# Latent norms in one stage, second expert choice and memory load in the query's stage, x stored in three parts

## The chip, the cores and the metric

The kernel runs on one core of a Trainium2 chip. The metric is the device time of one execution in microseconds (us); lower is better. All values are fp32.

## What is computed

Two blocks over one sequence of 512 tokens with 1024 features. The first block is a modulated mixer (an MLA attention branch and an RWKV branch) and a mixture of experts; the second has a mixer of three attentions (one of them over a memory of 256 rows) and a mixture of experts again. What matters here:

```python
def mla_branch(q_a, kv_a, ...):               # latents of 256 and 128 features
    q  = rms_norm(q_a, q_a_norm) @ w_uq
    kv = rms_norm(kv_a, kv_a_norm) @ w_ukv
    ...
def peer_ffn(h, w_query, sub_keys1, sub_keys2, expert_down, expert_up):
    ...                                       # per token and head: top 16 of 16384 experts
    u = jnp.take(expert_down, idx_blk, axis=0)
    act = jax.nn.gelu(jnp.einsum('bpd,bphkd->bphk', h_blk, u))
    vv = jnp.take(expert_up, idx_blk, axis=0)
    return jnp.einsum('bphk,bphkd->bpd', g_blk * act, vv)
def second_block(x, mem, ...):
    ...
    mn = rmsnorm(mem, mem_norm_g[l])
    mk, mv = jnp.split(mn @ w_mem_kv[l], 2, axis=-1)
    ...
    x = x + merged @ w_out[l]
    x = x + peer_ffn_2(rmsnorm(x, norm2_g[l]), ...)
```

With 8 heads of 16 experts, each token reads 128 rows of 8 KB (both halves of an expert), twice: 1 GB in all.

## The kernel before

x and h lie transposed in SBUF: features on the 128 partitions in 8 chunks, the 512 tokens (4 tiles of 128) along the row. The program is a sequence of stages. Each is one `nc.Block()`: every engine has its own instruction list in it, engines wait for each other by semaphores, and at its end all five meet at a barrier. When a stage's `Room` closes, POOL clears its semaphores one by one (line 77).

**The gather** (`Gather`, lines 199 to 318) runs beside most stages from the middle of the program on. Its unit is a beat, of which there are 1024: one expert for each of the 128 tokens of a tile. POOL issues an indirect DMA that brings 128 rows of 8 KB (1 MB) into one of 8 buffers (line 232); VectorE makes the dot product (line 298); ScalarE bends it and makes a diagonal of weights (lines 271, 278); TensorE adds the weighted rows in PSUM (line 252). A buffer is free for the next gather when TensorE has used it (`added`). Before a tile's first gather POOL waits for `chosen`, which VectorE raises when the tile's expert indices are written. At a tile's end the sums are turned and added to x (line 314), and `moved` rises by 2. Tiles 0 to 3 belong to the first block, 4 to 7 to the second, two tiles for each half of the tokens. `shared_out` deals a range of beats to the stages (`Beats`), and within a stage to its pieces of work; no table or planner sets the order.

**The places that the change touches**, in order of time:

1. `norm_stage` "nq" and "nk" (line 408) norm the two latents, one stage each; then `mla_heads_stage` (line 638) loads its weights and small tables and TensorE and VectorE wait for all six (`loaded`, 96).
2. `query_stage` "c0" (line 1514) projects the queries of all tokens, 16 chunks, and chooses the experts of tile 0, in 21 pieces on VectorE (`Choice.piece`). `choose_stage` "c1" (line 1474) loads keys and iota again and chooses those of tile 1, beside the first 58 beats.
3. `memory_stages` (line 1825): a stage of its own loads the memory into h's first half ("meml"), then come norm, projection, head norm and turning; a stage of its own ("mems") stores the result to DRAM. `choose_stage` "c23" then chooses for tiles 2 and 3.
4. `drain_stage` (line 1616) runs the last beats, 812 to 1033, alone. After it a stage of its own stores x (line 2020):

```python
sp.dma_start(out.rearrange("(c p) t -> p c t", p=P), xT[:]).then_inc(stored, 16)
sp.wait_ge(stored, 16)
```

Of the kernel before, what the change touches and what calls it, by code (L numbers as in the profile page):

```python
# [8 lines left out]
I32 = mybir.dt.int32  # L9
ALU = mybir.AluOpType  # L10
ACT = mybir.ActivationFunctionType
# [626 lines left out]
def mla_heads_stage(nc, k, z, g, cq, ckv, w_uq_in, w_ukv_in, qT, kT, v_tp, spare):  # L638

    with ExitStack() as stack:  # L640
        r = Room(nc, stack, "mlah")
        w_uq, w_ukv = r.sb("w_uq", [P, 2, MH * QH]), r.sb("w_ukv", [P, MH * (NOPE + VH)])
        gq, gk = r.sb("gq", [P, QH]), r.sb("gk", [P, QH])
        pos_i, pos = r.sb("pos_i", [P, TT], I32), r.sb("pos", [P, TT])
        freq = r.sb("freq", [P, 16])
# [8 lines left out]
        loaded, made, taken, sums, roots, heads, turned, turned_used, reduced, sines, chain = r.sem(  # L654
            "loaded", "made", "taken", "sums", "roots", "heads", "turned", "turned_used", "reduced", "sines", "chain")
# [5 lines left out]
        with nc.Block() as block:  # L661
            @block.sync
            def _(sp):
                sp.dma_start(w_uq[:], w_uq_in.rearrange("(c p) n -> p c n", p=P)).then_inc(loaded, 16)
                sp.dma_start(w_ukv[:], w_ukv_in).then_inc(loaded, 16)
                sp.dma_start(gq[:], g["q_norm"].to_broadcast([P, QH])).then_inc(loaded, 16)
                sp.dma_start(gk[:], g["k_norm"].to_broadcast([P, QH])).then_inc(loaded, 16)
                sp.dma_start(pos_i[:], g["positions"]).then_inc(loaded, 16)
                sp.dma_start(freq[:], g["inv_freq"].to_broadcast([P, 16])).then_inc(loaded, 16)

            @block.tensor
            def _(pe):
                pe.wait_ge(loaded, 96)
# [32 lines left out]
            def _(dve):  # L706
                link = Chain(dve, chain)
                dve.wait_ge(loaded, 96)
# [765 lines left out]
def choose_stage(nc, name, k, g, gather, qT, keys_in, keys_of, tiles, beats):  # L1474

    beats = beats.over(PIECES * len(tiles))
    with ExitStack() as stack:
        r = Room(nc, stack, name)
        choice = Choice(r, g, gather, qT, keys_in, keys_of)
        with nc.Block() as block:  # L1480
# [4 lines left out]
            @block.sync  # L1485
            def _(sp):
                choice.load(sp)

# [25 lines left out]
def query_stage(nc, name, k, g, gather, w_dram, hT, qT, tokens, keys_in, keys_of, tiles, rows, beats, later, first):  # L1514
# [7 lines left out]
    with ExitStack() as stack:  # L1522
# [7 lines left out]
        halves = [(t, at, u) for t, at in rows for u in range(2)]  # L1530
        assert len(halves) <= chunks
        with nc.Block() as block:  # L1532
# [83 lines left out]
def drain_stage(nc, gather, beats):  # L1616

    beats = beats.over(1)
    with nc.Block() as block:  # L1619
# [205 lines left out]
def memory_stages(nc, k, ins, cols, hT, kept_in_dram, beats, first_tile):  # L1825

    with ExitStack() as memory:
        a = Room(nc, memory, "mem")
        mT = hT[:, :, 0:NMEM]
        mkv, mv = hT[:, :, NMEM:2 * NMEM], a.sb("mv", [P, 4, 2, P])  # L1830
        load_stage(nc, "meml", [(mT, ins["memT"].rearrange("(c p) t -> p c t", p=P))])
        norm_stage(nc, "mn", k, mT, DC, D, cols("mem_norm_g_2"), mT, tokens=NMEM, beats=beats["mn"],
                   fetch=lambda sp: first_tile.fetch(sp, ins["w_mem_kv"]))
        project_beside_stage(nc, "mp", ins["w_mem_kv"], mT, DC, DC, mkv, NMEM, beats["mp"], first_tile)
        head_norm_stage(nc, "mh", ins["row_pick"], [(mkv[:, i, :], cols("mem_k_g"), GD, 1.0, mkv[:, i, :]) for i in range(4)],
                        tokens=NMEM, beats=beats["mh"])
        turn_stage(nc, "mt", k, [(tiles_of(mkv[:, 4 + i, :]), mv[:, i]) for i in range(4)], beats=beats["mt"])
        load_stage(nc, "mems", [(kept_in_dram[:, 0:4, :], mkv[:, 0:4, :]), (kept_in_dram[:, 4:8, :], mv[:].rearrange("p h j n -> p h (j n)"))])
# [82 lines left out]
def experts_and_second_mixer(nc, r, k, ins, cols, xT, hT, mod, first_tile):  # L1921
# [14 lines left out]
    memory_stages(nc, k, ins, cols, hT, memory, beats, first_tile)  # L1936
    choose_stage(nc, "c23", k, ins, gather, qT, ins["keys1"], keys_of_first, [at(2), at(3)], beats["choose"])
# [11 lines left out]
    drain_stage(nc, gather, Beats(gather, ends[1] + 48, BEATS))  # L1949
# [13 lines left out]
def build(nc, ins, where, out):  # L1963
    with ExitStack() as whole:
# [14 lines left out]
        with ExitStack() as mixer:  # L1979
# [5 lines left out]
            with ExitStack() as mla:  # L1985
                a = Room(nc, mla, "mla")
                qT, kT, v_tp = a.sb("qT", [QH, MH, S]), a.sb("kT", [QH, MH, S]), a.sb("v", [P, TT, MH, VH])
                norm_stage(nc, "nq", k, z[:, Z_QA:Z_KV], 2, 256, cols("q_a_norm"), z[:, Z_QA:Z_KV])
                norm_stage(nc, "nk", k, z[:, Z_KV:Z_R], 1, 128, cols("kv_a_norm"), z[:, Z_KV:Z_R])
# [138 lines left out]
```

## Time and profile before

| | |
|---|---|
| median of 3 runs | 4500.26 us (4499.76 to 4500.54) |
| profiled execution, its own time | 4515.62 us |
| its span, first to last instruction | 4513.5 us, 46438 instructions |
| busy: TensorE / VectorE / ScalarE / POOL | 71% / 56% / 19% / 25% |
| DMA | 1247.09 MB, mean 276 GB/s; the gather's queue 59.8% of 16 engines' span |
| mean granted TensorE clock | 0.799 |

A profiled execution is slower than the plain runs; shares and places are read from it, times are compared between plain runs. Busy shares are averages over stages with different limits. A timeline row gives start and duration in us, engine, line, operation, tiles out <- in, shapes, and in brackets how long the engine had been idle and what ended that. SPq is the queue of the engine that issues plain DMAs.

### The profile page before, as it was taken

The numbers are of one execution on the slowest core, as the hardware profiler recorded it, in microseconds if no ns is written. First come the engines' busy times: TensorE is split into PE (matmuls) and PEld (weight loads), VectorE is DVE, ScalarE is ACT, GpSimd is POOL, SyncE is SP. The second block draws the span as 40 slices with busy tenths as digits, with TensorE's granted clock in tenths as the row PEclk, the third lists the DMA queues.
The fourth block names the chain that finished last, engine by engine and source line by source line (L and its number), as shares of the span: only waits on it lengthen the run. The fifth ranks groups of instructions, "written<-read, shape, count | busy, mean of one in ns | idle before, by whom it ended". The sixth has DMA issues, their size and how long they took to land. (4 is left out here: it accounts for less than half of the span.)

```text
span 4513.5 us, 46438 instructions
## 1 busy us (share of the span) xinstructions
PE 3223.3 (71%) x16422; PEld 1618.5 (36%) x16422; DVE 2525.7 (56%) x6260; ACT 856.0 (19%) x2361; POOL 1147.0 (25%) x1028
## 2 busy tenths in 40 slices
PE   4966489786656556596868886686868977656666
PEld 3843388353122111252335552352335542111111
DVE  5547765434744577644744448644644548845554
ACT  1113100110111111113612011112621111111111
POOL 0000000000433344332323324231222324434443
PEclk9988688898768777796789987796889987766666
DMA  4510000111989899896879989685779989999998
GB/s 170 186 59 3 3 1 1 63 61 63 413 336 372 317 418 415 341 401 237 300 269 360 353 309 404 250 364 212 265 268 382 343 314 412 398 377 420 416 420 357
DMA packets 201940, 1247.09 MB, mean 276 GB/s; under 512 B 24620, under 2 KB 29100, under 8 KB 67252
## 3 DMA queue, kind: packets, MB, share of 16 engines
q0 software_dynamic: 147456, 1073.81, 59.8%
q1 hardware_dynamic: 53752, 170.43, 10.4%
q8 instruction: 125, 2.05, 0.2%
q14 instruction: 95, 0.78, 0.0%
q10 hardware_dynamic: 512, 0.03, 0.0%
HBM read 1239.68 MB, written 4.46 MB: 276 GB/s over the span
## 5 line engine op out<-in xcount | busy, mean ns | idle before, releaser
L232 POOL DMA_INDIRECT held_pair<-in_experts,held_expert x1024 | 1146.7, 1120 | 3336.3 <-PE held_acc L252 2115.2
L252 PE MATMUL held_acc<-held_pair,held_diag 64*64 64x512 f32 x8192 | 1420.5, 793 | 605.5 <-ACT held_diag L278 558.7
L298 DVE CUSTOM_DVE_ANT_0 held_pair<-held_pair,held_hrow 128x1024 f32<-128x1024 f32 x1024 | 1247.4, 1223 | 789.3 <-DMA held_pair<-in_experts,held_expert 717.1
L252 PEld LDWEIGHTS held_acc<-held_pair,held_diag 64*64 64x64 f32 x8192 | 275.5, 159 | 1476.1 <-ACT held_diag L278 1244.0
L278 ACT ACTIVATE held_diag<-held_bands,held_weight 128x64 f32<-128x64 f32 x1024 | 347.7, 340 | 1434.1 <-DVE held_weight L293 1425.1
L271 ACT ACTIVATE held_bent<-held_dot 128x2 f32<-128x2 f32 x512 | 104.0, 203 | 777.1 <-DVE held_dot L298 702.3
L1557 PE MATMUL c_ps<-held_hT,c_w 128*128 128x256 f32 (+1 forms) x480 | 146.2, 458 | 0.0
L617 PE MATMUL pgh_ps<-held_hT,pgh_w 128*128 128x256 f32 x608 | 141.0, 385 | 0.0
L617 PE MATMUL p2h_ps<-held_hT,p2h_w 128*128 128x256 f32 x576 | 133.9, 386 | 0.0
L1601 DVE COPY held_room<-c_ps 128x256 f32<-128x256 f32 (+1 forms) x48 | 24.7, 514 | 187.6 <-PE c_ps L1557 187.6
L617 PEld LDWEIGHTS pgh_ps<-held_hT,pgh_w 128*128 128x128 f32 x608 | 112.4, 190 | 41.3 <-issue 27.6
L531 PE MATMUL p_ps<-p_hhi,p_whi 128*128 128x512 f32 x272 | 107.6, 396 | 21.7 <-DVE p_wlo L550 21.7
L617 PEld LDWEIGHTS p2h_ps<-held_hT,p2h_w 128*128 128x128 f32 x576 | 106.5, 190 | 42.3 <-issue 29.2
L1557 PE MATMUL c_ps<-held_hT,held_first_tile 128*128 128x256 f32 (+1 forms) x288 | 97.0, 496 | 32.2 <-PEq L416 32.2
L293 DVE TENSOR_TENSOR held_weight<-held_bent,held_gate 128x2 f32<-128x2 f32 x512 | 79.9, 156 | 62.2 <-ACT held_bent L271 34.1
L1557 PEld LDWEIGHTS c_ps<-held_hT,c_w 128*128 128x128 f32 x480 | 90.1, 192 | 58.4 <-issue 50.7
L533 PE MATMUL p_ps<-p_hhi,p_wlo 128*128 128x512 f32 x272 | 106.6, 392 | 0.0
L532 PE MATMUL p_ps<-p_hlo,p_whi 128*128 128x512 f32 x272 | 106.6, 392 | 0.0
L1399 PE MATMUL c_scores<-c_keys,held_room 128*128 128x128 f32 x256 | 54.3, 348 | 61.4 <-DMA c_iota<-in_iota 52.8
L1339 PE MATMUL mg2h_ps<-held_hT,mg2h_w 128*128 128x256 f32 x256 | 66.9, 413 | 29.0 <-DMA mg2h_w<-in_w_fox_o 29.0
L1557 PEld LDWEIGHTS c_ps<-held_hT,held_first_tile 128*128 128x128 f32 x288 | 59.8, 213 | 72.2 <-issue 65.6
L271 ACT ACT_TABLE_LOAD x63 | 80.8, 1283 | 19.0 <-PEq L1532 17.9
(472 smaller groups left out, 3924.6 us busy)
## 6 DMA issues: line engine op xcount, KB each, us to landing
pgh_w<-in_w_in SPq DMA_DIRECT2D x38, 512.0 KB, 7.8
p2h_w<-in_w_in SPq DMA_DIRECT2D x36, 512.0 KB, 7.8
p_raw<-in_w_in SPq DMA_DIRECT2D x34, 512.0 KB, 3.7
p_w_ada<-in_w_ada SPq DMA_DIRECT2D x16, 1024.0 KB, 6.3
held_pair<-in_experts,held_expert POOLq DMA_INDIRECT x1024, 10.4
held_first_tile<-in_w_in SPq DMA_DIRECT2D x20, 512.0 KB, 8.0
c_w<-in_w_peer_q SPq DMA_DIRECT2D x20, 512.0 KB, 6.8
ada_w<-in_w_ada SPq DMA_DIRECT2D x4, 2048.0 KB, 10.6
```

What stands on the lines that cost most here:

```text
L232: pool.indirect_dma_start(self.pair[m % BUFS][:], None, self.layers[t // TT][0], bass.IndirectOffsetOnAxis(ap=self.expert[:, t % TT, s:s + ...
L252: last = pe.matmul(self.sum_of(i)[to * BAND:(to + 1) * BAND], diag[band, :], up[band, turn * WIDE:(turn + 1) * WIDE], start=s == 0, stop=s ...
L271: act.activation(self.bent[:, t % 2, at], self.dot[:, t % 2, at], self.layers[t // TT][1]).then_inc(self.bent_made, 1)
L278: act.activation(self.diag[m % DIAGS][:], self.k.bands[:], ACT.Copy, scale=self.weight[:, t % 2, s:s + 1]).then_inc(self.diag_made, 1)
L293: dve.tensor_tensor(self.weight[:, t % 2, at], self.bent[:, t % 2, at], self.gate[:, t % TT, at], ALU.mult).then_inc(self.weighed, 1)
L298: ins = dve.tensor_tensor_reduce(down, down, self.hrow[:, t % TT, :], 1.0, 0.0, ALU.mult, ALU.add, self.dot[:, t % 2, s:s + 1])
L531: pe.matmul(out, hi, hhi[:, c, :], start=c == 0, stop=False)
L532: pe.matmul(out, hi, hlo[:, c, :], start=False, stop=False)
L533: last = pe.matmul(out, lo, hhi[:, c, :], start=False, stop=c == kc - 1)
L617: last = pe.matmul(ps[n % 4][:, 0:tokens], w[n % WEIGHT_TILES][:, c, :], act_in[:, c, :], start=c == 0, stop=c == kc - 1)
L1339: last = pe.matmul(ps[n % 5][:, 0:tokens], w[i][m % 2][:, c, :], o[:, c, :], start=c == 0, stop=c == kc - 1)
L1557: last = pe.matmul(ps[n % 2][:, 0:tokens], w[n % W][:, c, :], hT[:, c, :], start=c == 0, stop=c == DC - 1)
```

## The change

1. `latent_norms_stage` takes the place of "nq" and "nk". Its SP issues the six loads of the heads, into tiles held outside; `mla_heads_stage` waits for the same landings (`landed`).
2. "c0" now gets tiles 0 and 1 and the beats that "c1" had; "c1" is gone. After the last chunk (`made`) and the last turned piece of h (`h_turned`), its SP loads the memory; "meml" is gone.
3. "mems" is gone: the third choice's SP stores the memory behind its keys and iota. The tile `mv` is held until that stage's end.
4. `drain_stage` stores x in three parts as `moved` reaches 12, 14 and 16: 256, 128 and 128 tokens, in runs of 1 KB and 512 bytes. The last stage is gone.

```diff
+def latent_norms_stage(nc, k, jobs, loads, landed):
...
+            @block.sync
+            def _(sp):
+                for dst, src in loads:
+                    sp.dma_start(dst, src).then_inc(landed, 16)
...
+            @block.vector
+            def _(dve):
+                link = Chain(dve, chain)
+                for j, (_, width, _) in enumerate(jobs):
+                    dve.wait_ge(ss_ready, j + 1)
+                    dve.tensor_scalar(mean[:, j], ss[j][:], 1.0 / width, EPS, ALU.mult, ALU.add).then_inc(mean_ready, 1)
+                for j, (src, _, gain) in enumerate(jobs):
+                    dve.wait_ge(root_ready, j + 1)
+                    link(dve.reciprocal(rstd[:, j], mean[:, j]))
+                    for c in range(src.shape[1]):
+                        dve.scalar_tensor_tensor(src[:, c, :], src[:, c, :], gain[:, c:c + 1], rstd[:, j], ALU.mult, ALU.mult)
...
@@ choose_stage
                 choice.load(sp)
+                for dst, src in saves:
+                    sp.dma_start(dst, src).then_inc(saved, 16)
+                sp.wait_ge(saved, 16 * len(saves))
@@ query_stage
+                if load:
+                    sp.wait_ge(made, chunks)
+                    sp.wait_ge(h_turned, len(halves))
+                    sp.dma_start(*load).then_inc(reloaded, 16)
+                    sp.wait_ge(reloaded, 16)
@@ drain_stage
+            sides = [(slice(0, HTILES * P), 2 * (TILES - HTILES)), (slice(HTILES * P, (TT - 1) * P), 2 * (TILES - 1)), (slice((TT - 1) * P, S), 2 * TILES)]
+            for tokens, moved in sides:
+                sp.wait_ge(gather.moved, moved)
+                sp.dma_start(out.rearrange("(c p) t -> p c t", p=P)[:, :, tokens], gather.xT[:, :, tokens]).then_inc(stored, 16)
+            sp.wait_ge(stored, 16 * len(sides))
@@ experts_and_second_mixer
-    query_stage(nc, "c0", k, ins, gather, ins["w_query"], hT, qT, S, ins["keys1"], keys_of_first, [at(0)], [at(t) for t in range(TT)], Beats(), Beats(), first_tile)
     beats = shared_out(gather, 0, half_done, {"choose1": 62, "mn": 8, "mp": 50, "mh": 12, "mt": 4, "choose": 144})
-    choose_stage(nc, "c1", k, ins, gather, qT, ins["keys1"], keys_of_first, [at(1)], beats["choose1"])
+    query_stage(nc, "c0", k, ins, gather, ins["w_query"], hT, qT, S, ins["keys1"], keys_of_first, [at(0), at(1)], [at(t) for t in range(TT)],
+                Beats(), beats["choose1"], first_tile, load=(memory_halves(hT)[0], ins["memT"].rearrange("(c p) t -> p c t", p=P)))
```

How the instructions stand now, at three places (UNCONDITIONAL_BRANCH is an engine's step into or out of a stage).

**VectorE at the latent norms** (nq, nk and nl are the norm stages, mix_z holds the latents, mlah and latent the heads' tiles). Before:

```order
L445 UNCONDITIONAL_BRANCH
L450 TENSOR_SCALAR nq_mean<-nq_ss 128x512
L452 RECIPROCAL nq_rstd<-nq_root 128x512
L454 SCALAR_TENSOR_TENSOR mix_z<-mix_z,held_columns,nq_rstd 128x512 x2
L416 UNCONDITIONAL_BRANCH
L445 UNCONDITIONAL_BRANCH
L450 TENSOR_SCALAR nk_mean<-nk_ss 128x512
L452 RECIPROCAL nk_rstd<-nk_root 128x512
L454 SCALAR_TENSOR_TENSOR mix_z<-mix_z,held_columns,nk_rstd 128x512
L416 UNCONDITIONAL_BRANCH
L705 UNCONDITIONAL_BRANCH
L709 TENSOR_SCALAR mlah_gq<-mlah_gq 128x96
```

And now:

```order
L674 UNCONDITIONAL_BRANCH
L679 TENSOR_SCALAR nl_mean<-nl_ss 128x512 x2
L682 RECIPROCAL nl_rstd<-nl_mean 128x512
L684 SCALAR_TENSOR_TENSOR mix_z<-mix_z,held_columns,nl_rstd 128x512 x2
L682 RECIPROCAL nl_rstd<-nl_mean 128x512
L684 SCALAR_TENSOR_TENSOR mix_z<-mix_z,held_columns,nl_rstd 128x512
L646 UNCONDITIONAL_BRANCH
L743 UNCONDITIONAL_BRANCH
L747 TENSOR_SCALAR latent_gq<-latent_gq 128x96
```

The work is the same; both means stand ahead of the first reciprocal, and one stage change is gone.

**SP from the query's last weights to the norm of the memory** (c is the choice and the query, first_tile the first weights of the next stage). Before:

```order
L1543 DMA held_first_tile<-in_w_query 128x1024
L1532 UNCONDITIONAL_BRANCH
L1485 UNCONDITIONAL_BRANCH
L1387 DMA c_keys<-in_keys 128x256
L1388 DMA c_iota<-in_iota 128x16
L1480 UNCONDITIONAL_BRANCH
L114 UNCONDITIONAL_BRANCH
L117 DMA held_hT<-in_memT 128x8x256
L113 UNCONDITIONAL_BRANCH
L417 UNCONDITIONAL_BRANCH
L195 DMA held_first_tile<-in_w_mem_kv 128x1024
```

And now:

```order
L1586 DMA held_first_tile<-in_w_query 128x1024
L1592 DMA held_hT<-in_memT 128x8x256
L1575 UNCONDITIONAL_BRANCH
L417 UNCONDITIONAL_BRANCH
L195 DMA held_first_tile<-in_w_mem_kv 128x1024
```

Two stages and the second load of keys and iota are gone; the memory's load stands behind the query's weights.

**SP from the turning of the memory to the third choice.** Before:

```order
L1656 UNCONDITIONAL_BRANCH
L114 UNCONDITIONAL_BRANCH
L117 DMA memory_scratch<-held_hT 128x4x256
L117 DMA memory_scratch<-mem_mv 128x1024
L113 UNCONDITIONAL_BRANCH
L1485 UNCONDITIONAL_BRANCH
L1387 DMA c_keys<-in_keys 128x256
L1388 DMA c_iota<-in_iota 128x16
L1480 UNCONDITIONAL_BRANCH
```

And now:

```order
L1714 UNCONDITIONAL_BRANCH
L1524 UNCONDITIONAL_BRANCH
L1425 DMA c_keys<-in_keys 128x256
L1426 DMA c_iota<-in_iota 128x16
L1528 DMA memory_scratch<-held_hT 128x4x256
L1528 DMA memory_scratch<-mem_mv 128x1024
L1519 UNCONDITIONAL_BRANCH
```

The two stores have moved behind keys and iota, into the choice's stage.

## Rows read from the trace of the kernel before

**Rows 1.** Windows of three gather stages: columns in its first line

```profile
core 0: us, PE busy (x) PEld busy (x) DVE busy (x) ACT busy (x) POOL busy (x), PEclk, DMA share, GB/s
...
1117.00:1271.00 154.00, 88.45 (x464) 21.73 (x464) 117.23 (x361) 25.58 (x87) 72.78 (x62) 0.70 0.99 406
...
1527.00:1900.00 373.00, 221.54 (x1203) 58.27 (x1202) 275.16 (x824) 68.75 (x231) 159.90 (x138) 0.76 0.96 390
...
3966.00:4495.00 529.00, 364.82 (x1712) 60.19 (x1704) 269.76 (x533) 84.24 (x318) 217.96 (x208) 0.65 1.00 413
```

**Rows 2.** Timeline, latent norms to first heads product: start us, us, engine, line

```profile
275.93 1.98 PE L440 MATMUL nq_ss<-nq_sq,held_ones 128*128 128x512 f32 x4 [1.79 <-ACT nq_sq L429]
...
277.95 0.69 DVE L450 TENSOR_SCALAR nq_mean<-nq_ss 128x512 f32<-128x512 f32 x1 [2.99 <-PE nq_ss L440]
...
279.34 3.35 DVE L452 RECIPROCAL nq_rstd<-nq_root 128x512 f32<-128x512 f32 x1 [0.69 <-ACT nq_root L432]
...
282.73 1.41 DVE L454 SCALAR_TENSOR_TENSOR mix_z<-mix_z,held_columns,nq_rstd 128x512 f32<-128x512 f32 x2
...
291.99 0.75 DVE L454 SCALAR_TENSOR_TENSOR mix_z<-mix_z,held_columns,nk_rstd 128x512 f32<-128x512 f32 x1
...
293.00 0.38 SPq L664 DMA_DIRECT2D mlah_w_uq<-in_w_uq  x1
...
300.66 5.10 PE L680 MATMUL mlah_ps<-mlah_w_uq,mix_z 128*128 128x384 f32 x8 [13.48 <-DMA mlah_freq<-in_inv_freq]
...
310.19 2.85 PE L680 MATMUL mlah_ps<-mlah_w_uq,mix_z 128*128 128x384 f32 x8 [2.61 <-DVE mlah_kr L731]
```

**Rows 3.** Timeline, seam between query and second choice

```profile
1115.74 0.29 DVE L1471 SCALAR_TENSOR_TENSOR held_expert<-c_found 128x128 uint32<-128x128 f32 x1
...
1118.25 1.07 POOL L232 DMA_INDIRECT held_pair<-in_experts,held_expert  x1 [1117.79 <-SPq L1480]
...
1120.86 0.50 DVE L1409 MAX8 c_v<-c_scores 128x8 f32<-128x128 f32 x2 [4.82 <-PE c_scores L1399]
...
1124.60 1.25 DVE L298 CUSTOM_DVE_ANT_0 held_pair<-held_pair,held_hrow 128x1024 f32<-128x1024 f32 x1 [1.28 <-DMA held_pair<-in_experts,held_expert]
```

**Rows 4.** Timeline, SP at the load of the memory

```profile
1282.44 0.38 SPq L117 DMA_DIRECT2D held_hT<-in_memT  x1
...
1288.19 0.33 SPq L195 DMA_DIRECT2D held_first_tile<-in_w_mem_kv  x1
```

**Rows 5.** DMA queues, window 1282:1288: packets, MB, share of 16 engines

```profile
q1 hardware_dynamic: 1040, 1.05, 51.2%
```

**Rows 6.** Timeline, store of the memory and start of third choice

```profile
1516.73 0.40 SPq L117 DMA_DIRECT2D memory_scratch<-held_hT  x1
...
1523.06 0.33 SPq L1387 DMA_DIRECT2D c_keys<-in_keys  x1
...
1529.71 0.94 POOL L232 DMA_INDIRECT held_pair<-in_experts,held_expert  x1 [21.84 <-PE held_acc L252]
```

**Rows 7.** Timeline, end of the program

```profile
4503.69 0.76 DVE L314 TENSOR_TENSOR held_xT<-held_turn,held_xT 128x256 f32<-128x256 f32 x2 [0.81 <-PE held_turn L262]
...
4504.72 0.40 SPq L2020 DMA_DIRECT2D out_xT<-held_xT  x1
```

**Rows 8.** DMA issues: engine, op, count, KB each, median us to landing

```profile
out_xT<-held_xT SPq DMA_DIRECT2D x1, 2048.0 KB, 7.1
...
memory_scratch<-held_hT SPq DMA_DIRECT2D x1, 512.0 KB, 4.0
```

**Rows 9.** DMA queues, window 4504:4514, the store of x

```profile
q1 hardware_dynamic: 1040, 2.10, 56.0%
```

**Rows 10.** DMA queues, window 534:541, pieces of 512 bytes

```profile
q1 hardware_dynamic: 800, 0.36, 18.5%
```

**Rows 11.** Timeline, PE's first products in the drain stage

```profile
3965.43 4.55 PE L252 MATMUL held_acc<-held_pair,held_diag 64*64 64x512 f32 x20 [16.93 <-PEq L1532]
```

**Rows 12.** DMA, window 3960:3970: GB/s in 40 slices of 0.25 us

```profile
GB/s 0 0 0 0 0 0 0 0 0 0 0 0 0 0 0 0 0 0 0 0 0 0 0 0 0 0 0 0 0 0 0 0 0 0 33 0 0 164 328 33
```

More of the change, by code:

```diff
@@ L635, with _ @@
 WEIGHT_TILES = 5
-def mla_heads_stage(nc, k, z, g, cq, ckv, w_uq_in, w_ukv_in, qT, kT, v_tp, spare):
+def latent_norms_stage(nc, k, jobs, loads, landed):
+    with ExitStack() as stack:
+        r = Room(nc, stack, "nl")
+        whole = sum(src.shape[1] for src, _, _ in jobs)
+        sq, mean, rstd = r.sb("sq", [P, whole, S]), r.sb("mean", [P, 2, S]), r.sb("rstd", [P, 2, S])
+        ss = [r.ps(f"ss{u}") for u in range(2)]
+        sq_ready, ss_ready, mean_ready, root_ready, chain = r.sem("sq_ready", "ss_ready", "mean_ready", "root_ready", "chain")
+        with nc.Block() as block:
+            @block.sync
+            def _(sp):
+                for dst, src in loads:
+                    sp.dma_start(dst, src).then_inc(landed, 16)
+            @block.scalar
+            def _(act):
+                at = 0
+                for src, _, _ in jobs:
+                    for c in range(src.shape[1]):
+                        act.activation(sq[:, at, :], src[:, c, :], ACT.Square).then_inc(sq_ready, 1)
+                        at += 1
+                for j in range(2):
+                    act.wait_ge(mean_ready, j + 1)
+                    act.activation(mean[:, j], mean[:, j], ACT.Sqrt).then_inc(root_ready, 1)
+            @block.tensor
+            def _(pe):
+                at = 0
+                for j, (src, _, _) in enumerate(jobs):
+                    n = src.shape[1]
+                    for c in range(n):
+                        pe.wait_ge(sq_ready, at + 1)
+                        last = pe.matmul(ss[j][:], k.ones[:], sq[:, at, :], start=c == 0, stop=c == n - 1)
+                        at += 1
+                    last.then_inc(ss_ready, 1)
+            @block.vector
[7 more added lines that the diff above has]
+                    link(dve.reciprocal(rstd[:, j], mean[:, j]))
+                    for c in range(src.shape[1]):
+                        dve.scalar_tensor_tensor(src[:, c, :], src[:, c, :], gain[:, c:c + 1], rstd[:, j], ALU.mult, ALU.mult)
@@ L1511, in _, with query_stage @@
                         beats.dve(dve, PIECES * j + i)
-def query_stage(nc, name, k, g, gather, w_dram, hT, qT, tokens, keys_in, keys_of, tiles, rows, beats, later, first):
+def query_stage(nc, name, k, g, gather, w_dram, hT, qT, tokens, keys_in, keys_of, tiles, rows, beats, later, first, load=None):
     chunks = 2 * PH
@@ L1613, in _, with drain_stage @@
                         later.dve(dve, PIECES * (j - 1) + i)
-def drain_stage(nc, gather, beats):
+def drain_stage(nc, gather, beats, out):
     beats = beats.over(1)
-    with nc.Block() as block:
+    with ExitStack() as stack, nc.Block() as block:
+        stored = Room(nc, stack, "drain").sem("stored")
+        @block.sync
+        def _(sp):
+            sides = [(slice(0, HTILES * P), 2 * (TILES - HTILES)), (slice(HTILES * P, (TT - 1) * P), 2 * (TILES - 1)), (slice((TT - 1) * P, S), 2 * TILES)]
[3 more added lines that the diff above has]
+            sp.wait_ge(stored, 16 * len(sides))
         @block.gpsimd
@@ L1948, in experts_and_second_mixer @@
                     beats["choose"], later, first_tile)
-    drain_stage(nc, gather, Beats(gather, ends[1] + 48, BEATS))
+    drain_stage(nc, gather, Beats(gather, ends[1] + 48, BEATS), out)
 def y_of(t):
```

82 lines of the change are left out of this document (38 added, 44 removed).

## The prediction, made before the change was run

> **What bounds the kernel now.** I read three things in this order. First the busy times of the gather's stages [rows 1]: in the stage of the second choice, in that of the third and in the drain stage the 16 DMA engines are busy for 0.99, 0.96 and 1.00 of the time at 390 to 413 GB/s. VectorE, the busiest engine after TensorE, has 117 of 154 us and 275 of 373 us. So inside a gather stage the transfers of the expert rows set the pace, and an edit there is worth what it does to the DMA engines. The reader should also see what such a stage can't give: nothing between its ends gets shorter if an instruction of VectorE or ScalarE leaves it. Second come the seams, where the stages meet, in the timeline [rows 2 to 4, 6]: there nothing computes, nothing is gathered, and one load, store or hand-over ends the pause. Time taken out of a seam has no cover and comes back whole, unless the next stage starts with another wait. Third comes the end [rows 7, 8]: one 2 MB store that nothing covers. All parts of the change sit at seams or at the end, so I price them one by one.
>
> **A, the latent norms.** Before, the first stage runs mean, root, reciprocal, two products, then the second stage the same for one chunk, and only then the heads' six loads are issued: first at 293.00, and the first product and VectorE's first operation start at 300.66 [rows 2]. These 7.7 us hold nothing but the loads. Now the loads are issued where the first norm starts, ahead of its first product at 275.93. Issue to last landing took 300.66 - 293.00 = 7.7 us, so they land by 283.6, ahead of VectorE's last product. What is then late is VectorE itself. Its row of the merged stage, from the row of the first norm: the sums of the first two chunks end at 277.9 (275.93 + 1.98); those of the third take half of 1.98, to 278.9. The first mean runs 277.95 to 278.64; the second waits for the third chunk and ends at 278.9 + 0.69, about 279.65; both means stand ahead of the first reciprocal, which thus starts 0.3 us later than at 279.34. Then 3.35 + 1.41 + 3.35 + 0.75 with short gaps: 288.6. From the last product to the next stage's first issue is 0.26 (292.74 to 293.00), so the heads start at 288.9 instead of 300.66: **11.8 us**. Bounds: TensorE's granted clock is low at 300.66, where a token tile's eight products take 5.10 us, and high at 310.19, where they take 2.85 [rows 2]. VectorE waits for these products, so two passes that fall into the lower level cost 4.5 us, and one that leaves it gives 2.3: 7.3 to 14.1. I take the same clocks as before, since TensorE again idles about 10 us ahead of the heads (13.5 before).
>
> **B, the second choice in the query's stage.** The last expert index is written at 1115.74 + 0.29 = 1116.03, and the first gather is issued at 1118.25 [rows 3]: POOL clears 13 semaphores and changes block between them. Now POOL already waits in the same block, and I estimate 0.3 us to its issue: **1.9 us**. VectorE also no longer waits 4.82 us for keys and scores (to 1120.86), but that is hidden: its first gather operation waits for the first pair, which lands 6 us after the issue (1124.60), and the stage is full of transfers from there [rows 1]. If VectorE set the pace instead, it would be worth 4.8; if POOL's wait costs as much as the seam, 0. SP's queue now also holds the load of the memory, behind the last weights; nothing stands behind it but the stage's end, which is over 100 us later. It is finished long before the first gather, since VectorE's choice of the first tile still lies between.
>
> **C, the load of the memory.** From its issue at 1282.44 to the next stage's first issue at 1288.19 are **5.7 us** [rows 4]. The pause ahead of 1282.44 stays, since the stage ends with gathers in flight as before. The load itself, 1.05 MB at 51.2% of 6 us, or 3.1 us of all engines [rows 5], moves to where the query's last chunks are done and the DMA engines idle. I allow 5.2 to 5.7.
>
> **D, the store of the memory.** From its first issue at 1516.73 to the keys' issue at 1523.06 are **6.3 us** [rows 6]. The stores now stand in SP's queue behind keys and iota, so the scores wait for nothing new. The next stage's first refill by POOL came 6.65 us after the keys' issue (1529.71). By C's row the two stores need 3.1 us of the engines, so they are through before that refill. If that cover is gone, they push the gather back by as much: 3.2 to 6.3.
>
> **E, the store of x.** The last part is a quarter of it, in pieces of 512 bytes. The whole store took 56.0% of 10 us, or 5.6 us, of all engines [rows 9]; pieces of 512 bytes, with a few smaller, took 18.5% of 7 us for 0.36 MB [rows 10], which is 1.9 us for 0.52 MB. So it lands 7.1 - 5.6 + 1.9 = 3.4 us after its issue instead of 7.1 [rows 8]: +3.7. At worst it takes the 4.0 of a store of 512 KB. The stage change from 4504.45 to 4504.72 goes [rows 7]: +0.2. Against it: the third quarter is stored beside the gather, where DMA is busy 1.00 [rows 1], so its 1.9 us are paid in full (at worst 4.0). The first half goes out as the drain stage starts, 3965.4 [rows 11]; the gather's bytes come back at 3968.5 and flow from 3969.3 [rows 12]. With 1.5 us ahead of the bytes (7.1 - 5.6) and 3.1 of transfer the half ends at about 3970, so I charge 0.4 (at worst 3.1). **1.6 us**, between -3.8 and 3.9.
>
> Of this step a rule speaks against the change. The Trainium skill, page DMA: Bandwidth & Descriptors, section Anatomy of one DMA, gives each transfer a fixed cost of about 2.0 us plus its bytes at 436 GB/s. By it the 2 MB store takes an estimated 6.8 us, and the trace's 7.1 agrees; three stores pay two fixed costs more, and if both were exposed, the sum below would be 4.0 us smaller. In the drain stage many gathers are in flight at once, so I charge bytes and not latency.
>
> **Sum.** 11.8 + 1.9 + 5.7 + 6.3 + 1.6 = 27.3 us. The profiled execution took 4515.62 us with a span of 4513.5, some 15 us above the median of the runs, 4500.26; the stretches priced here are short and I take them over as they are. **4500.3 - 27.3 = 4473.0 us.** About 0.2%, or 9 us, is what a measurement of this kernel can tell from no change.
>
> **The rivals.**
> 1. *The gather takes back what the seams give.* The stages that follow B, D and E are full of transfers [rows 1], and the moved stores add to them: B 0, D 3.2, E -3.8, so 11.8 + 0 + 5.7 + 3.2 - 3.8 = 16.9 and 4483.4 us. For it speaks the share of 0.96 to 1.00; against it the idle stretches in which the stores would run [rows 6, 12]. Chance 0.08.
> 2. *TensorE's clock in the heads.* A falls to 7.3, so 22.8 and 4477.5 us. For it speaks that both levels occur in four passes [rows 2]; against it that the pause ahead has nearly its old length. Chance 0.07.
> 3. *Slower: the drain stage's stores hold up the gather.* 212 gathers run there in 529 us [rows 1], 2.5 us each, with no slack. Parts A to D and the shorter last store give 11.8 + 1.9 + 5.7 + 6.3 + 3.9 = 29.6; it decides the sign by 9 us once the two early stores cost 38.6 us, 0.18 us on each gather. At 0.2 us each, 42 us, the time is 4512.7. For it: writes in pieces of 512 bytes to 1 KB beside reads are not seen at this place. Against it: alone, such pieces move 0.36 MB in 1.3 us [rows 10], and 1.5 MB in 38.6 us would be seven times slower. Chance 0.03.
> 4. *The change does not do what it says at C and D*: the pauses grow by what the moved transfers took, because the stages' ends and not the transfers set them. With C and D at 0, E at -3.8 and B at 0 it gives 8.0 and 4492.3, within the bound. SP's issue right behind each pause [rows 4, 6] speaks against it. Chance 0.02.
>
> **How the numbers follow.** My forecast has 0.80. All low ends together give 7.3 + 0 + 5.2 + 3.2 - 3.8 = 11.9 (4488.4), all high ends 14.1 + 4.8 + 5.7 + 6.3 + 3.9 = 34.8 (4465.5). The low ends hardly fall together; the two largest, A by 4.5 and D by 3.1, do so at 19.7, which is 4480.6. The range 4466 to 4481 holds this and rival 2 and leaves out rival 1 and the others, with a little of the forecast. Faster: 0.80 + 0.08 + 0.07 = 0.95; same 0.02; slower 0.03.
>
> **What would show it.** A: the heads' first product about 12 us earlier, waiting for VectorE's last product and no longer for a load. B: the first gather less than 0.5 us behind the last index. C: SP goes from the choice's end straight to the weights of the memory. D: keys issued first behind that seam, and the first refill within 7 us of them. E: a last store of 512 KB that lands in 3 to 4 us, and a drain stage at most 3 us longer. I am wrong if the span loses less than 20 us, and first where the first refill of D, or the drain stage, comes later than here.

## The result, and the profile after

The changed kernel took 4463.21 us, median of five runs (4448.04 to 4470.42), against 4500.54 of five runs of the kernel before: ratio 0.9914 (0.9888 to 0.994). That is 0.9% faster, and the interval (95%) stays clear of no change: 37 us instead of the forecast 27.3, 2.8 us below the low end of the range. The profiled execution took 4451.28 us (span 4449.5, mean granted clock 0.805; before 4513.5 and 0.799). It lies 12 us below the median of its kernel, where that of the kernel before lay 15 us above; so a profiled execution is not slower as such, as was said ahead of the prediction, and of the 64 us between the two spans some 27 are the luck of which executions were profiled.

First the rows that answer to those of before. The timeline of the merged norms up to the heads' first products [rows 2], and the same view of the second choice [rows 3], the memory's load [rows 4], its store [rows 6] and the end [rows 7]:

```profile
275.83 0.38 SPq L650 DMA_DIRECT2D latent_w_uq<-in_w_uq  x1
...
276.55 2.84 PE L670 MATMUL nl_ss<-nl_sq,held_ones 128*128 128x512 f32 x6 [1.79 <-ACT nl_sq L657]
...
279.43 0.69 DVE L679 TENSOR_SCALAR nl_mean<-nl_ss 128x512 f32<-128x512 f32 x1 [0.17 <-PE nl_ss L670]
280.03 3.34 DVE L682 RECIPROCAL nl_rstd<-nl_mean 128x512 f32<-128x512 f32 x1
...
288.12 0.75 DVE L684 SCALAR_TENSOR_TENSOR mix_z<-mix_z,held_columns,nl_rstd 128x512 f32<-128x512 f32 x1
...
289.18 4.41 PE L718 MATMUL mlah_ps<-latent_w_uq,mix_z 128*128 128x384 f32 x8 [9.79 <-PEq L646]
...
1062.66 0.38 SPq L1592 DMA_DIRECT2D held_hT<-in_memT  x1
...
1093.23 0.29 DVE L1509 SCALAR_TENSOR_TENSOR held_expert<-c_found 128x128 uint32<-128x128 f32 x1
1093.56 0.50 DVE L1447 MAX8 c_v<-c_scores 128x8 f32<-128x128 f32 x2
...
1093.81 1.08 POOL L232 DMA_INDIRECT held_pair<-in_experts,held_expert  x1 [1093.35 <-DVE held_expert L1509]
...
1257.24 0.33 SPq L195 DMA_DIRECT2D held_first_tile<-in_w_mem_kv  x1
...
1257.73 4.63 PE L440 MATMUL mn_ss<-mn_sq,held_ones 128*128 128x256 f32 x11 [14.49 <-ACT mn_sq L429]
...
1483.82 0.36 SPq L1425 DMA_DIRECT2D c_keys<-in_keys  x1
...
1484.69 0.43 SPq L1528 DMA_DIRECT2D memory_scratch<-held_hT  x1
...
1491.44 0.94 POOL L232 DMA_INDIRECT held_pair<-in_experts,held_expert  x1 [16.59 <-PE held_acc L252]
...
3905.57 6.96 PE L252 MATMUL held_acc<-held_pair,held_diag 64*64 64x512 f32 x40 [16.92 <-PEq L1575]
...
4443.80 0.76 DVE L314 TENSOR_TENSOR held_xT<-held_turn,held_xT 128x256 f32<-128x256 f32 x2 [0.81 <-PE held_turn L262]
...
4444.58 0.37 SPq L1675 DMA_DIRECT2D out_xT<-held_xT  x1
```

The heads' first product no longer waits for a load but for the stage change behind VectorE's last product (288.12 + 0.75), and starts at 289.18 instead of 300.66. The first gather stands 0.29 us behind the last index. SP goes straight to the weights of the memory. The keys are issued ahead of the stores.

The DMA issues (KB each, median us to landing) [rows 8], the last of these lines being that of the window 4444:4449 alone, and a window in the drain stage, as long as that of before, with the columns of [rows 1]:

```profile
out_xT<-held_xT SPq DMA_DIRECT2D x1, 1024.0 KB, 4.5
out_xT<-held_xT SPq DMA_DIRECT2D x2, 512.0 KB, 13.4
...
out_xT<-held_xT SPq DMA_DIRECT2D x1, 512.0 KB, 3.2
```

```profile
3906.00:4435.00 529.00, 361.34 (x1712) 60.07 (x1704) 269.01 (x533) 84.23 (x318) 220.45 (x208) 0.66 1.01 416
```

The drain stage works as before. From its first product to the last store's issue it takes 4444.58 - 3905.57 = 539.0 us, where before it took 539.3.

So every seam gave about its price. That is 28 of the 64 us by which the spans differ; the rest lies where the change has no edit. The larger part of the rest is in the second block: from its mixer's first product to the end the traces take 2628.3 us before and 2602.5 after, 25.8 us, of which the end's store explains some 4. That stretch takes anything from 2597 to 2630 us in the traces of this case, and 2614 to 2628 in the four kernels that have no edit in it, so nothing is read from it. A smaller part, 7.5 us, comes back in trace after trace, and the experiments follow it: the solve of the RWKV state (`rwkv_solve_stage`, TensorE and VectorE alone). Its first product starts at 540.6 before and at 525.4 after, and the stage takes 256.1 and 248.6 us. Nearly the same window over each solve (columns as above), before and after:

```profile
540.00:796.00 256.00, 227.35 (x1984) 212.58 (x1984) 157.44 (x275) 0.00 (x0) 0.00 (x0) 0.87 0.00 1
```

```profile
525.00:773.00 248.00, 219.93 (x1984) 205.79 (x1984) 157.13 (x275) 0.00 (x0) 0.00 (x0) 0.90 0.00 1
```

The same 1984 products and VectorE's same 157 us; only the granted clock differs, 0.87 and 0.90, and TensorE's busy time with it. The solve takes the four token tiles (its chunks) one after the other, each in 27 steps of products. The place is seen in the timeline of the second chunk's last steps (25 and 26, its output and its state; "end products" below), first before, then after:

```profile
649.05 1.09 PE L1160 MATMUL rsolve_bank<-rsolve_A3T,rsolve_MdT 128*64 128x128 f32 x16 [0.78 <-DVE rsolve_MdT L1215]
...
651.63 0.66 PE L1160 MATMUL rsolve_bank<-rsolve_MdT,rsolve_A3T 128*128 128x64 f32 x4 [1.03 <-DVE rsolve_Pa L1217]
...
655.26 1.11 PE L1160 MATMUL rsolve_bank<-rsolve_MdT,rsolve_A3T 128*128 128x64 f32 x4
```

```profile
631.10 1.09 PE L1198 MATMUL rsolve_bank<-rsolve_A3T,rsolve_MdT 128*64 128x128 f32 x16 [0.78 <-DVE rsolve_MdT L1253]
...
633.68 0.66 PE L1198 MATMUL rsolve_bank<-rsolve_MdT,rsolve_A3T 128*128 128x64 f32 x4 [1.03 <-DVE rsolve_Pa L1255]
...
636.49 0.66 PE L1198 MATMUL rsolve_bank<-rsolve_MdT,rsolve_A3T 128*128 128x64 f32 x4
```

Same waits, 0.78 and 1.03 us, as in all four chunks of both kernels. Behind them the third batch of the same products takes 1.11 us before and 0.66 after: TensorE has the lower of its two levels (1.2 GHz) there before, the higher (2.4 GHz) after; the granted clock is 0.50 in the window 654:656 before and 1.00 in 635:637 after. The last two chunks have it low in both kernels.

### The profile page after: what moved, and what is told of

It is laid out like the page before. It is cut to its first block and busy times, and to the rows that moved or that the text cites. A ratio compares the mean times of both kernels' runs of the same rounds, so it can differ in the third digit from the quotient of the medians.

```text
span 4449.5 us, 46374 instructions
## 1 busy us (share of the span) xinstructions
PE 3185.9 (72%) x16422; PEld 1600.7 (36%) x16422; DVE 2525.2 (57%) x6260; ACT 855.1 (19%) x2361; POOL 1156.4 (26%) x1028
## 3 DMA queue, kind: packets, MB, share of 16 engines
q8 instruction: 125, 2.05, 0.2%
## 5 line engine op out<-in xcount | busy, mean ns | idle before, releaser
L298 DVE DVE_READ_ACCUMULATOR2_ANT held_dot<- 128x1 f32 x1024 | 84.1, 82 | 0.0
```

The costliest lines, as they stand in the source:

```text
L298: ins = dve.tensor_tensor_reduce(down, down, self.hrow[:, t % TT, :], 1.0, 0.0, ALU.mult, ALU.add, self.dot[:, t % 2, s:s + 1])
```

## The experiments

Every kernel was compared with runs of the kernel before in the same set on the same chip: 35 of them for the first four rows, 33 for the next four and 17 for the last four. It ran 12 times itself, but after_warm 10 times, after_third and after_both 6, after_fill 5. "Heads" and "solve" are the start of the heads' first product and the length of the solve in us, in the one trace of each kernel. Below, differences of means are given beside the ratios of the table, since the two differ by up to 5 us.

| run | ratio (95%) | median, lowest to highest us | heads | solve |
|---|---|---|---|---|
| a_only | 0.9973 (0.9957 to 0.999) | 4482.5, 4469.2 to 4493.1 | 289.8 | 248.6 |
| memory_only | 0.9976 (0.996 to 0.9992) | 4482.6, 4474.3 to 4498.0 | 300.1 | 256.1 |
| e_only | 1.0004 (0.9987 to 1.0021) | 4492.3, 4484.5 to 4510.8 | 302.1 | 256.1 |
| after_no_a | 0.9962 (0.9944 to 0.998) | 4478.9, 4466.5 to 4491.7 | 300.6 | 256.1 |
| after_again | 0.9939 (0.992 to 0.9957) | 4471.6, 4463.7 to 4484.1 | 290.3 | 248.6 |
| after_pad20 | 0.999 (0.9972 to 1.0009) | 4496.5, 4489.2 to 4506.1 | 304.5 | 255.9 |
| after_pad8 | 0.9948 (0.9928 to 0.9968) | 4478.6, 4467.1 to 4488.7 | 296.5 | 250.1 |
| after_warm | 0.994 (0.9921 to 0.996) | 4472.3, 4463.4 to 4482.5 | 289.0 | 255.9 |
| after_third | 0.9942 (0.9923 to 0.996) | 4470.5, 4458.3 to 4477.9 | 289.8 | 243.9 |
| before_fill | 0.9973 (0.9954 to 0.9991) | 4484.1, 4465.3 to 4498.8 | 299.9 | 240.7 |
| after_fill | 0.9887 (0.9867 to 0.9907) | 4450.2, 4443.4 to 4451.7 | 290.2 | 234.5 |
| after_both | 0.9904 (0.9879 to 0.9929) | 4458.0, 4441.1 to 4469.6 | 288.0 | 236.0 |

**The parts by themselves.** a_only is the kernel before with this edit and what it calls:

```diff
-                norm_stage(nc, "nq", k, z[:, Z_QA:Z_KV], 2, 256, cols("q_a_norm"), z[:, Z_QA:Z_KV])
-                norm_stage(nc, "nk", k, z[:, Z_KV:Z_R], 1, 128, cols("kv_a_norm"), z[:, Z_KV:Z_R])
+                    latent_norms_stage(nc, k, [(latents[0], 256, cols("q_a_norm")), (latents[1], 128, cols("kv_a_norm"))], loads, landed)
```

> Kernel before with the latent norms alone in one stage. Theory (the named terms add, and the rest of the gain is TensorE's granted clock in stages that the change doesn't touch, where low stretches move with the time at which a stage starts): the heads start 11 to 12 us earlier, and the total is 4500.5 - 11.5 = 4489.0 plus whatever the solve and the second mixer give or take by their clock, 4474 to 4496, with a spread from run to run that is wider than the 6 us of the kernel before; a solve that is shorter than 256.1 us shows fewer stretches at the lower clock in it, instruction for instruction the same otherwise. Rival (a part of the change is worth more than priced): the total falls by 11.5 plus the same surplus in every run, the surplus sitting in the latent norms or the heads; the solve stays at 256 us.

Mean 4483.1 against 4497.0: 13.9 us, within the theory's values (12.2 by the ratio). The solve is 248.6 us with nothing else changed, so A alone moves it: in the traces without added products or pads it takes 256.1 us four times with the old norms, and 248.6, 248.6, 248.6 and 243.9 with the merged ones.

memory_only (the kernel before with B, C and D) and e_only (with the stores of x):

```diff
-    choose_stage(nc, "c1", k, ins, gather, qT, ins["keys1"], keys_of_first, [at(1)], beats["choose1"])
...
+                Beats(), beats["choose1"], first_tile, load=(memory_halves(hT)[0], ins["memT"].rearrange("(c p) t -> p c t", p=P)))
```

```diff
+            for tokens, moved in sides:
+                sp.wait_ge(gather.moved, moved)
+                sp.dma_start(out.rearrange("(c p) t -> p c t", p=P)[:, :, tokens], gather.xT[:, :, tokens]).then_inc(stored, 16)
```

> Kernel before with the second choice in the query's stage, the memory's load there and its stores in the third choice (B, C and D), and nothing else. Nothing ahead of the query's stage is touched, so by the theory everything up to its start takes what it took before, a solve near 256 us included; the gain in the seams is 1.9 + 5.7 + 6.3 - 1.0 = 12.9 us, the total 4487.6, and the second mixer's halves may differ by a few us with their clock: 4478 to 4494. Rival (B, C and D are worth more than priced, since the gather runs fuller from then on): 4465 to 4477, the surplus in the gather's own stages (the third choice, the drain).

> Kernel before with x stored in three parts in the drain stage, and nothing else. Theory: only the drain stage and the end change, 4 us: 4496.5, in runs that spread as little as those of the kernel before (under 6 us), 4493 to 4499. Rival (the parts cost or give something in the drain beyond the end): the drain stage differs from 539.3 us by over 2 us, or the total is below 4492 or above 4500.

memory_only: mean 4483.9, 13.1 us (10.8 by the ratio) where the seams had been priced at 12.9, and the solve untouched. e_only: mean 4495.5, 1.5 us; its interval holds 4 us as well as nothing. Both rivals fall. The expected narrow spread fell too: e_only's runs reach over 26 us, and the 35 runs of the kernel before, which had looked as narrow as 0.8 us in three, over 36.5 (4478.96 to 4515.48). The longer runs have the lower granted clock, by and large (0.807 in the shortest, 0.796 to 0.799 in the three longest). The difference of means of 35 and 12 runs, with standard deviations of 6 to 9 us, carries a standard error of some 2.5 us.

after_no_a is the changed kernel with A's edit taken back.

> Changed kernel without the merged latent norms (B, C, D and E stay). Theory: the named terms give 12.9 + 4 = 16.9 us, so 4483.6, and since nothing ahead of the query's stage is touched, the stages up to there take what they took before (a solve near 256 us): 4474 to 4490. Rival (the surplus belongs to B, C, D or E): 4463.2 + 11.5 = 4474.7 or less, with a solve of 256 us.

Mean 4479.0, 18.0 us (17.1 by the ratio), solve 256.1. The single parts' 13.1 + 1.5 = 14.6 make it 4482.4. The rival asked for 4474.7 or less; the mean lies 4.3 us above it, twice the mean's own standard error, which speaks against it.

**The changed kernel again**, twice, unchanged (after_again, after_third).

> The changed kernel once more, with more runs. The 35 runs of the kernel before reach from 4479 to 4515 us, mean 4497.0, and go with the mean granted clock (0.796 to 0.807); the five runs of the changed kernel had a mean clock of 0.8048 against 0.8021 there. Theory (the forecast's 27.3 us are about the whole effect, and the first five runs drew a high clock): mean 4466 to 4471, as 4497.0 less the single parts' 13.9, 13.1 and 1.5 makes 4468.5, with runs from about 4450 to 4485. Rival (the solve that is 7.5 us shorter in every trace with A comes on top of the priced terms for good): 4497.0 - 27.3 - 7.5 = 4462, mean 4458 to 4464. In both the solve is 248.6 us in the trace.

> The changed kernel a third time. 12 runs on another chip gave a ratio of 0.9939 (0.992 to 0.9957) against 33 runs of the kernel before, which is 27.4 us of 4500.5. Theory (the forecast's 27.3 us are the effect, and the first five runs drew high): ratio 0.992 to 0.996. Rival (a surplus of 7.5 us for good, 34.8 us in all): 0.9923 or less. The solve takes 248.6 us again.

The mean of after_again, 4473.4, lies above both expectations, but the kernel before moves from set to set as well: its mean is 4504.4 in the 33 runs of this set and 4495.8 in the 17 of the next, on the same chip. So the comparison within a set counts. 0.9939 and 0.9942 of 4500.26 are 4472.8 (4464.3 to 4480.9) and 4474.2 us (4465.6 to 4482.3); the differences of means are 31.0 and 26.1 us. The theory's 0.992 to 0.996 holds. The rival's 0.9923 stands at the edge of both intervals, so they speak against it and do not shut it out. The first five runs had a mean clock of 0.8048; the kernel before had 0.8021 in its 35. The expected solve of 248.6 us held in one trace only: after_third shows 243.9 at a clock of 0.92, with the lower level left in one chunk's end products.

**Is it the norms or the time at which things start?** after_pad20, and after_pad8 with 8 in place of 20:

```diff
+                    pad_stage(nc, 20)
                     latent_norms_stage(nc, k, [(latents[0], 256, cols("q_a_norm")), (latents[1], 128, cols("kv_a_norm"))], loads, landed)
```

> Changed kernel with a stage of 20 chained fills on VectorE (128x512, some 11 us in all) right ahead of the latent norms, so that the heads and the solve start where they did before the change, but by merged norms. Theory (the solve's low stretches depend on when it starts): the solve takes 256.1 us again, the prepare stage some 2 us more; mean 4468.5 + 11 + 7.5 = 4487 if all of it reaches the end, 4479 to 4490. Rival (the shorter solve comes from the merged norms themselves): the solve stays at 248.6, mean 4468.5 + 11 = 4479.5 or less.

> Changed kernel with a stage of 8 chained fills on VectorE (some 4.5 us) right ahead of the latent norms. It tells at what start the solve changes: by the theory it is either 248.6 or 256.1 (a whole low stretch more or less), with nothing in between beyond 1 us, and the mean is 4468.5 + 4.5 = 4473, or 4480.5 with the longer solve. Rival (the shorter solve comes from the merged norms themselves): 248.6 and 4473.

A fill took 0.66 us from start to start, so the pads are 13 and 5 us. With 20 the heads start 14.2 us later than in after_again, and the solve is back at 255.9 us, with the merged norms in place: the rival falls. The ratio goes from 0.9939 to 0.999, or 23 us; in the traces it is 14.2 ahead of the heads, 7.3 in the solve and 3.0 in the two stages that prepare and turn its inputs (94.9 instead of 91.9). With 8 the solve takes 250.1, 1.5 us off the steps that were expected.

after_warm:

```diff
+                for _ in range(12):
+                    pe.matmul(idle[:], k.ones[:], sq[:, 0, :], start=True, stop=True)
```

> Changed kernel with 12 more products of TensorE in the latent norms' stage (ones by squares, into a bank that nobody reads), so that TensorE doesn't idle for the 9.8 us ahead of the heads. By the prediction's bounds of A a pass that leaves the lower level gives 2.3 us: the first tile's eight products take 2.85 us instead of 4.4, the granted clock of the heads' first 5 us rises from 0.66 to 1.00, and the heads' stage is 1.5 to 4.5 us shorter than 77.9. If the heads' shift decides the solve again, it is 248.6 or 256.1. Total: 4464 to 4468 if only the heads gain, 4472 if the solve is lengthened. Rival (the clock doesn't follow TensorE's work at this distance): granted clock and stage as they were.

The timeline of the heads' first products:

```profile
289.04 2.82 PE L721 MATMUL mlah_ps<-latent_w_uq,mix_z 128*128 128x384 f32 x8 [0.30 <-PEq L647]
```

With TensorE at work up to 0.30 us before, they take 2.82 us instead of 4.41, and the heads' stage 76.5 instead of 77.9. And yet nothing is won (0.994): the two stages that prepare and turn are 3.1 us longer and the solve takes 255.9 us, with a start within 0.1 us of after_again's, which had 248.6. So the start alone doesn't decide. That it is what TensorE did ahead is likely but rests on one trace.

**Taking the lower level away.** before_fill and after_fill give TensorE products in the solve's waits, into a PSUM bank that the next step overwrites:

```diff
+                            if step in (23, 25):
+                                pe.matmul(bank[n % 8][:, 0:2 * P], k.ones[:], bT[:, 0, 0:2], start=True, stop=True)
...
+                            if step == 5 and hf == 0:
+                                pe.wait_ge(taken, n - 7)
+                                for _ in range(3):
+                                    pe.matmul(bank[n % 8][:], k.ones[:], bT[:, 0], start=True, stop=True)
```

> Kernel before, and in the solve TensorE gets products into a bank that the next step starts anew, where it waits for VectorE: three of 512 columns ahead of step 5, one of 256 ahead of steps 23 and 25, for each of the four chunks. Theory (the solve's 256.1 and 248.6 us differ only in which of the same products run at the lower clock, and the clock falls after TensorE's waits): the granted clock of the solve rises from 0.87 to 0.95 or more; steps 5 and 6 take 2.1 us each instead of 3.8 and 3.1, the products of steps 25 and 26 some 5.6 us less in each chunk that has them at the lower clock; the solve takes 230 to 245 us, total 12 to 25 us less than before. Rival (the clock is lowered there whatever TensorE did ahead): 0.87 and 256 us, or more by the added products, 3 us for a chunk at most.

> Changed kernel with the same products in the solve's waits. Theory: the solve takes within 2 us of what it takes in the kernel before with these products, since then neither start decides which products run at the lower clock; total 5 to 18 us less than the changed kernel's. Rival: 248.6 us, or more by the added products.

The window over the solve, in before_fill and in after_fill:

```profile
536.50:777.00 240.50, 226.66 (x2024) 203.23 (x2024) 157.44 (x275) 0.00 (x0) 0.00 (x0) 0.94 0.00 1
```

```profile
526.00:760.50 234.50, 219.97 (x2024) 197.13 (x2024) 157.45 (x275) 0.00 (x0) 0.00 (x0) 0.97 0.00 1
```

Forty matmul instructions more (2024 for 1984), and a solve that is 15.4 and 14.1 us shorter, at a clock of 0.94 and 0.97. The timeline of after_fill shows the filled waits, and step 5 behind them:

```profile
630.17 0.60 PE L1191 MATMUL rsolve_bank<-held_hT,held_ones 128*128 128x256 f32 x2
631.12 1.09 PE L1200 MATMUL rsolve_bank<-rsolve_A3T,rsolve_MdT 128*64 128x128 f32 x16 [0.35 <-DVE rsolve_MdT L1259]
...
647.82 2.84 PE L1209 MATMUL rsolve_bank<-held_hT,held_ones 128*128 128x512 f32 x6
652.00 2.05 PE L1167 MATMUL rsolve_bank<-rsolve_Md,rsolve_MdT 128*128 128x128 f32 x16 [1.34 <-DVE rsolve_A4T L1244]
```

Step 5 starts where it did (651.97 in the changed kernel) and takes 2.05 us instead of 3.78:

```profile
651.97 3.78 PE L1167 MATMUL rsolve_bank<-rsolve_Md,rsolve_MdT 128*128 128x128 f32 x16 [4.22 <-DVE rsolve_A4T L1238]
```

The rival (a clock that is lowered whatever TensorE did) falls. before_fill's runs are 12.6 us faster in the mean (12.2 by the ratio), within the 12 to 25 expected. Three expectations missed. The two solves differ by 6.2 us and not by 2, since in before_fill the end products of the last two chunks begin at the higher level and fall on their way (the third chunk's from 0.66 to 1.11 us a batch); before_fill's clock is 0.94, a little under the 0.95 asked for; and after_fill's median is 20 us below that of the changed kernel in the same set (4470.5), where 5 to 18 were expected. It has the lowest ratio here, 51 us below the kernel before (48 by the means), but on five runs, and the solve gives only 14 of the 20 us.

after_both adds ten products in the norms' stage to after_fill:

> Changed kernel with the products in the solve's waits and, in the latent norms' stage, ten products of ones by squares. Theory: the heads are 1.5 us shorter as they were with twelve such products, and the solve doesn't lose the 7.3 us that it lost there: it takes within 2 us of the changed kernel with products in the solve alone; total within 3 us of that kernel's, or up to 5 us less. Rival: a solve longer by about 7 us.

The heads' stage is 75.5 us and the solve 236.0, within the 2 us; the attention stage between them loses 3.7 us (69.6 instead of 65.9). Its median is 7.9 us above after_fill's, where at most 3 were expected; the intervals overlap, and the two are not told apart. With the same products in the solve its median lies 12 us below that of the changed kernel in the set, so what they are worth in the whole stands no closer than 12 to 20 us.

## Why the prediction was right and wrong

The five terms in us, as forecast, in the pair of traces of the result, and as the difference of means over the traces of all kernels here (for A 5 traces without the edit and 6 with it, leaving out pads and products added to the norms; for the others 4 and 10):

| term | forecast | this pair | all traces | measured as |
|---|---|---|---|---|
| A | 11.8 | 11.5 | 11.9 | start of the heads; over all traces counted from the first norm product, 24.5 and 12.6 |
| B | 1.9 | 1.9 | 1.9 | last index to first gather, 2.2 and 0.3 |
| C | 5.7 | 5.2 | 5.5 | TensorE's pause ahead of the memory's norm, 20.0 and 14.5 |
| D | 6.3 | 5.3 | 4.3 | POOL's pause ahead of the third choice's first gather, 20.3 and 16.0 |
| E | 1.6 | 4.5 | 3.0 | VectorE's last addition to the end, 9.1 and 4.9, less what the drain stage grew, 538.1 and 539.3 |
| sum | 27.3 | 28.4 | 26.6 | |

**A** came as priced: the loads were early, both means stand ahead of the first reciprocal, and the heads start 300.66 - 289.18 = 11.5 us earlier (11.8), or 12.1 counted from the first norm product, which starts 0.6 us later in this trace (276.55, before 275.93). Rival 2, the clock in the heads, did not come: their stage took 77.9 us, before 78.9.

**B**: the first gather 0.29 us behind the index instead of 2.2, 1.9 us (1.9). VectorE's next operation at 1093.56 no longer waits.

**C**: SP's load is gone from the seam. TensorE's pause there fell from 19.68 to 14.49 us, 5.2 us, the low end of 5.2 to 5.7; the row before was

```profile
1288.69 5.18 PE L440 MATMUL mn_ss<-mn_sq,held_ones 128*128 128x256 f32 x16 [19.68 <-ACT mn_sq L429]
```

**D** was priced too high. POOL's pause fell from 21.84 to 16.59 us, 5.3 us for the 6.3. The first refill came 1491.44 - 1483.82 = 7.6 us after the keys, later than the 7 us named as a sign of error; but in the four traces that still have the old store it came 6.4 to 7.6 us after them, so that sign told nothing. What was mis-sized is the seam itself: in the three other traces with the old store it took 4.65 us from the store's issue to the keys', not 6.33 (a_only: 1492.12 to 1496.77), and its two stores landed 3.0 and 3.8 us after their issue, not 4.0 and 5.5.

```profile
1492.12 0.40 SPq L117 DMA_DIRECT2D memory_scratch<-held_hT  x1
...
1496.77 0.33 SPq L1425 DMA_DIRECT2D c_keys<-in_keys  x1
```

**E** was priced too low, by less than this pair shows. The last store lands 3.2 us after its issue (3.4 forecast). From VectorE's last addition to the end of the span it is 4.9 us instead of 9.1, 4.2 us, in every trace with the edit. The two early stores were charged 1.9 and 0.4 us. In this pair the drain stage is 0.3 us shorter, but one trace can't tell that: it took 536.6 to 539.3 us in four traces without the stores and 537.7 to 540.9 in ten with them, on average 1.2 us more. So they cost something between nothing and the charge. The 512 KB beside the gather took 23.5 us to land (the median 13.4 of two, the other 3.2), and nobody waited for it. Rivals 1 and 3 wanted a drain stage that gets longer by 7 us and by some 40. The further fixed costs of three stores did not show: one of the three was exposed, as before. The figures that the prediction takes for them from the Trainium skill, page DMA: Bandwidth & Descriptors, section Anatomy of one DMA, are given there for transfers that GpSimd issues. These are SP's, and the landings here, 3.2, 4.5 and 7.1 us for 512, 1024 and 2048 KB, lie within 0.3 us of the estimates by those figures.

The two larger comparisons give 27.4 and 26.1 us (each with some 8 us to either side), the forecast is 27.3 and the terms make 26.6 or 28.4. That these agree so closely is partly luck: D was too high and E too low by 1 to 3 us each, and each comparison would fit 20 us as well. Rival 4 is out too, by C's 5.2 us.

**What failed is the step from the five terms to the range**: "the stretches priced here are short and I take them over as they are". With it every stage without an edit was left, without a reason, at the time that it had before; "I take the same clocks as before" was worked out for the heads, where it held, and for nothing behind them. The range was built from the bounds of the five terms alone, on three runs of the kernel before that lay within 0.8 us, and the result lies below even all their high ends together (4465.5). What the runs showed in its place: the stages without an edit move. The shift ahead of the solve changed which of its products run at the lower level, 7.5 us in that stage alone (12.2 in after_third), and a pad of 13 us took it back; the second block from its mixer on moved by 32 us between traces; and larger samples of either kernel spread over 20 to 42 us. No term, no rival and no bound held any of this. Which of it carried the first result 10 us beyond the forecast stays open: its five runs lie at the low edge of what the later runs give (4458 to 4484 us), and its interval, 0.9888 to 0.994, and theirs overlap.

**What stays open.** What decides which products get the lower level isn't settled: a_only, after and after_again agree to 0.1 us, after_third differs, and equal starts gave 248.6 and 255.9. Nor is it shown where A's surplus goes: 11.5 us in the seam, 7.5 in the solve and 2 ahead of it make 21, but a_only's runs are 13.9 us faster (4.5 to 19.4 by its ratio). The other way round it is the same: by the ratios the changed kernel gains 9 or 10 us over after_no_a. So something behind the solve may give part of the gain back. From the second mixer's start to the end the traces take 2597 to 2630 us, and one trace per kernel can't tell 10 us in that. That the first five runs' higher clock is chance is argued from the later runs, not shown by itself.

## What to carry to other kernels

Price a seam by the row of its load or store, as here: the five terms came within 3 us each. Look at that row in more than one trace: D's store was 6.3 us long in one and 4.65 in three. And when a change shifts the start of stages that TensorE paces, leave room for those stages too: read the granted clock in small windows, count the stretches at the lower level, and put the price of one more and one fewer into the range. Where TensorE waits for a microsecond or four between products, cheap products in the wait can be worth as much as a seam (here 14 to 15 us in the stage, 12 to 20 in the whole).

## What the hardware showed that was not expected

- The solve's length comes in steps, with the same products: in the traces without products added to it 255.9 or 256.1 us, 248.6 to 250.1, and 243.9, as the end products of three, two or one of its four chunks fell to the lower level.
- A wait of 0.78 and one of 1.03 us between small products stood ahead of a fall of the clock while TensorE was busy again, in three chunks of the kernel before and two of the changed one; in the other chunks the very same waits had no fall behind them, so the waits alone don't decide. With one product of 256 columns in each, and three longer ones in the wait of 4.2 us, after_fill's solve stayed at the higher level from some 6 us behind its start up to the fourth chunk's last products; with the same products before_fill's last two chunks fell all the same, so filling helps and doesn't settle it.
- 512 KB stored beside the gather landed after 23.5 us, alone after 3.2; the drain stage of some 539 us was 1.2 us longer on average with the early stores in it, which is no more than it differs from trace to trace.
- Three runs within 0.8 us said little about the spread: 35 later runs of the same kernel reached over 36.5 us, 33 on another chip over 42, and the means of two sets on that chip differ by 8.5 us.
